# Own-token projections moved from a block of their own into the gaps between narrow products, in a kernel of one layer on eight cores

## The chip, the cores and the metric

The kernel runs on the 8 cores of one Trainium2 chip, as one program with a different slice of the input on each core. The time is the device time of the slowest core in microseconds (us). Cores 0 to 3 and 4 to 7 are the two dies. PE is the matrix engine, ACT the scalar engine, DVE the vector engine, POOL GpSimd, SP the engine that issues most loads.

## The reference

One layer over 512 tokens of width 2048, in float32:

```python
h = rms_norm(x, ln_mix)
proj = einsum('bsd,de->bse', h, w_in)            # 2048 -> 4 head groups
# ret: q k v g | gla: q k v g lr | sb: q k v | dn: qkv z b a
y = concat([silu(ret_g) * head_rms_norm(retention(ret_q, ret_k, ret_v)),
            silu(gla_g) * head_rms_norm(gla(gla_q, gla_k, gla_v, gate(gla_lr))),
            head_rms_norm(stick_breaking(sb_q, sb_k, sb_v)),
            silu(dn_z) * head_rms_norm(gated_deltanet(silu(conv(dn_qkv)), dn_b, dn_a))])
x = x + einsum('bse,ed->bsd', y, w_mix_out)
x = x + cross_attention(rms_norm(x), rms_norm(mem), w_q, w_kv, w_o)   # 256 memory tokens
x = x + squared_relu_mlp(rms_norm(x), w_up, w_down)                   # hidden 8192
return rms_norm(x, ln_final)
```

Each group has 4 heads of width 128. The delta network convolves q, k and v over 4 tokens before its SiLU.

## The kernel before

Each core owns 64 of the 512 tokens. Keys and values are needed of all earlier tokens, so every core computes them for 512 columns itself; queries and gates it needs for its own 64 tokens alone. Every float32 product is made of three or four products of rounded parts: a weight slab of 128 x 2048 lands in `w_raw`, ACT copies it rounded to `w_hi` (`split_hi`), DVE subtracts to get `w_lo` (`split_lo`), and only then can PE use both.

The first part of the program works through a list of slabs, `STREAM`, which sets the order on all engines.

- A **narrow** slab is 128 output columns of `w_in` over all 2048 rows. Its product (L558 to L560) is 48 matmuls of 512 token columns into one bank, and DVE evicts it with the token's scale into `kv` (`evict`, L1515). There are 31 of them, numbered by `n`: 0 is the small one (low-rank rows, beta, decay), the others are the keys and values of the heads.
- An **own** slab is 128 rows of the 4352 columns that are needed for own tokens only. Here the own tokens' activations (`own_st`, high and low part side by side, 128 columns) are the stationary operand, and the weights stream (L599). Quarter q = 0 has 2048 columns into four banks, q = 1 has 1280 into three. `prev_st` adds 16 earlier tokens for the delta convolution (L596). After a quarter ACT copies the banks (`own_copy`), and PE folds high and low rows together and turns the result (`own_fold`, L608). All 32 own slabs stand ahead of narrow slab 3.

The list before begins with narrow 0, three own, narrow 1, five own, narrow 2, then 24 own slabs, then narrow 3 to 30. Beside the slabs run **mixers**: generators on PE, ACT and DVE that yield at fixed points. `plan` says which mixer runs beside which slab. On PE a mixer takes one step after each group of three matmuls from the fourth on (`running and k >= 3`), up to `SEG`. On ACT and DVE a slab's turn is: split the next slab, then run the mixer's segment. Beside narrow slabs 4 to 19 run the four delta heads, four segments each; then four retention heads, two GLA pairs and four stick-breaking heads.

The delta mixer alternates between the engines. On DVE its segment 0 forms the decay and inverts 32 x 32 blocks (`dn_x`), on which PE's next step waits; segment 1 couples the blocks (`take_block_v`) and convolves the next head (`delta_conv`); segment 2 couples the larger halves (`take_v`); segment 3 carries the state over four tiles (`dn_st`, `dn_vn`) and ends in `y_out`.

There are three `w_raw` buffers and a fourth, `extra_raw`, used while own slabs run; two of `w_hi`. SP requests a slab when the last slab in its buffer is multiplied (`slab_mul`). Narrow products alternate between banks `G[0]` and `G[1]` from n = 4 on.

```python
narrow_ps = lambda n: G[1 if n < 4 else n % 2]
```

After the last slab SP waits for `slab_mul` of all slabs and loads the 208 wide slabs of 1 MB (mix output, cross-attention, MLP) through a ring of 13 buffers, since these share memory with the first part. That second part is not touched by the change.

Of the kernel before, what the change touches and what calls it, by code (L numbers as in the profile page):

```python
# [6 lines left out]
F32 = mybir.dt.float32  # L7
# [65 lines left out]

SEMS = """
# [3 lines left out]
dnq_sq dnq_l2 dn_sq dn_l2 gla_l bcast_rows bcast_ps dn_qk vt_ready dnq_ready dn_gram dn_tok dn_x dn_u dn_uev dn_v  # L78
# [5 lines left out]
score_low score_max score_exp pm_hi u_hi dve_chain gla_sums glaq_ready q_scales u_relu key_hi  # L84
# [3 lines left out]
def build(nc, x_cols, mem, positions, w_in, w_own, gla_w_up, dn_a_log, dn_dt_bias, w_mix_out, w_cross_q, w_key_t, w_value,  # L88
# [36 lines left out]
    PREV = 16  # L125
    HK = KT // 2


    dn_kv = lambda h: [(C_DN + (1 + t) * GW + h * P, 2 * (h % 2) + t) for t in range(2)]
# [5 lines left out]
    NARROW = [None, *dn_kv(0), *dn_kv(1), *ret_kv(0), *dn_kv(2), *ret_kv(1), *dn_kv(3), *ret_kv(2), *ret_kv(3),  # L135
              *gla_kv(0), *gla_kv(1), *sb_kv(0), *sb_kv(1), *sb_kv(2), *sb_kv(3)]
    KV_TILES = 14

    OWN_COLS = [4 * GW, 2 * GW + GW // 2]
    own_slabs = lambda q, a, b: [("own", q, k) for k in range(a, b)]  # L140
    STREAM = [("narrow", 0, 0), *own_slabs(0, 0, 3), ("narrow", 1, 0), *own_slabs(0, 3, HK), ("narrow", 2, 0),
              *own_slabs(0, HK, KT), *own_slabs(1, 0, KT), *(("narrow", n, 0) for n in range(3, len(NARROW)))]
    SLABS = len(STREAM)
    OWN_END = [STREAM.index(("own", q, KT - 1)) for q in range(2)]
    AFTER_OWN = OWN_END[1] + 1

    TAKE_OWN = OWN_END[0] + 4
    TAKE_SMALL = 4
# [5 lines left out]
    SLOT, LAST, USES = [], [], []  # L154
    for kind, _, _ in STREAM:
        latest = [max([w for w, s in enumerate(SLOT) if s == slot], default=-1) for slot in range(RAW)]
        slot = latest.index(min(latest if kind == "own" else latest[:RAW - 1]))
        LAST.append(latest[slot])
        USES.append(SLOT.count(slot) + 1)
        SLOT.append(slot)  # L160
# [22 lines left out]
    w_in_v = kview(w_in[0])  # L183
# [9 lines left out]
    with ExitStack() as ctx:  # L193
# [60 lines left out]
        with ExitStack() as scope:  # L254
            sb = alloc(scope)
            sb("above", [P, 2, KT, S])
            with ExitStack() as parts:
                w_raw = alloc(parts)("w_raw", [P, RAW - 1, SLAB])
            w_lo = sb("w_lo", [P, RAW - 1, SLAB], F32R)
# [3 lines left out]
            with ExitStack() as parts:  # L263
                sb = alloc(parts)
                sb("first_tiles", [P, 2, S])
                own_st = sb("own_st", [P, KT, 2, T], F32R)
                prev_st = sb("prev_st", [P, KT, 2, PREV], F32R)
                own_z = sb("own_z", [P, 4, S])
                prev_z = sb("prev_z", [2 * PREV, GW])
            sb = alloc(scope)  # L270
            kv = sb("kv", [P, KV_TILES, S])
            own = sb("own", [P, O_N, T])
            dnq = sb("dnq", [P, NH, PREV + T])
# [11 lines left out]
            fold_prev = sb("fold_prev", [2 * PREV, PREV])  # L285
# [10 lines left out]
            with ExitStack() as opening:  # L296
# [11 lines left out]
                with ExitStack() as parts:  # L308
                    extra_raw = alloc(parts)("extra_raw", [P, SLAB])
                extra_lo = sb("extra_lo", [P, SLAB], F32R)  # L310
            with ExitStack() as parts_dn:
# [7 lines left out]
                with ExitStack() as parts:  # L319
                    sb = alloc(parts)  # L320
                    own_tmp = sb("own_tmp", [P, NH * NH, T])
# [43 lines left out]
        own_tiles = lambda o: own[:, o:o + NH]  # L365

        OWN_PS = [[M[2], M[3], M[4], M[5]], [M[4], M[5], G[0]]]
# [1806 lines left out]
```

## Time and profile before

| | us |
|---|---|
| median of three runs | 1305.22 |
| the runs | 1303.86 to 1380.19 |
| profiled execution, device time | 1301.22 |
| its span on the slowest core (6) | 1299.5 |
| PE busy in the span | 1128.1 (87%) |
| DVE busy | 857.1 (66%) |
| ACT busy | 691.1 (53%) |

The share of busy time is an average over two parts that are limited by different things. The page's 40 slices show it: the DMA digits are 2 to 3 from about 200 to 600 us and 9 after that. All times in the text are from core 6 of the profiled execution.

### The profile page before, as it was taken

The numbers are of one execution on the slowest core, as the hardware profiler recorded it, in microseconds if no ns is written. First come the engines' busy times: TensorE is split into PE (matmuls) and PEld (weight loads), VectorE is DVE, ScalarE is ACT, GpSimd is POOL, SyncE is SP. The second block draws the span as 40 slices with busy tenths as digits, with TensorE's granted clock in tenths as the row PEclk, the third lists the DMA queues.
The fourth block names the chain that finished last, engine by engine and source line by source line (L and its number), as shares of the span: only waits on it lengthen the run. The fifth ranks groups of instructions, "written<-read, shape, count | busy, mean of one in ns | idle before, by whom it ended". The sixth has DMA issues, their size and how long they took to land.

```text
span 1299.5 us, 14750 instructions; the slowest of 8 cores (1285.3 to 1299.5 us)
## 1 busy us (share of the span) xinstructions
PE 1128.1 (87%) x6084; PEld 867.4 (67%) x6084; DVE 857.1 (66%) x862; ACT 691.1 (53%) x689; POOL 39.6 (3%) x119
## 2 busy tenths in 40 slices
PE   6976779999999999998587899998988987877765
PEld 3653557878787888887465699766866665544444
DVE  4658647585754344321678875888888887877776
ACT  6646552323231232232676775777777766666664
POOL 6000000000000300000000000000000000000000
PEclk9988879999999999899697998987888888989998
DMA  9456552232222232212999998799999999999992
GB/s 279 150 165 220 181 159 67 68 95 66 66 66 66 65 97 66 62 37 95 328 331 340 346 336 277 242 337 346 339 336 346 338 340 337 339 345 341 336 346 99
DMA packets 103701, 285.78 MB, mean 220 GB/s; under 512 B 9025, under 2 KB 70481, under 8 KB 74706
## 3 DMA queue, kind: packets, MB, share of 16 engines
q1 hardware_dynamic: 100960, 282.17, 66.3%
q10 hardware_dynamic: 2674, 2.67, 0.7%
q8 instruction: 48, 0.79, 0.2%
q14 instruction: 19, 0.16, 0.0%
HBM read 284.29 MB, written 0.52 MB: 219 GB/s over the span
## 4 chain that ended last, share of the span: by engine, by line
PE 60%; DMA 20%; DVE 11%; ACT 6%; issue 2%; another core or an unknown queue 1%; DVEq 0%; SPq 0%; ACTq 0%
DMA ring_raw<-in_w_mlp_down_dram 15%; PE slab_ps L558 10%; PE slab_ps L560 9%; PE slab_ps L559 9%; PE mix_ps L955 6%; DVE ring L1961 5%; PE mix_ps L952 5%; PE slab_ps L955 2%; DMA ring_raw<-in_w_mlp_up_dram 2%; PE mix_ps L965 2%; ACT ring_hi L1353 2%; ACT w_hi L1076 2%; PE slab_ps L965 2%; PE slab_ps L952 2%; DVE w_lo L1505 2%
## 5 line engine op out<-in xcount | busy, mean ns | idle before, releaser
L1961 DVE TENSOR_TENSOR ring<-ring_raw,ring_hi 128x2048 fp32r<-128x2048 f32 x208 | 468.3, 2287 | 83.7 <-ACT ring_hi L1353 83.2
L1353 ACT ACTIVATE ring_hi<-ring_raw 128x2048 fp32r<-128x2048 f32 x208 | 394.5, 1914 | 113.7 <-DMA ring_raw<-in_w_mlp_down_dram 68.0
L558 PE MATMUL slab_ps<-act_hi,w_hi 128*128 128x512 f32 (+1 forms) x496 | 213.5, 430 | 15.8 <-DVE act_lo L1535 11.7
L560 PE MATMUL slab_ps<-act_hi,w_lo 128*128 128x512 f32 (+1 forms) x496 | 198.0, 399 | 0.0
L559 PE MATMUL slab_ps<-act_lo,w_hi 128*128 128x512 f32 (+1 forms) x496 | 197.6, 398 | 0.0
L1505 DVE TENSOR_TENSOR w_lo<-w_raw,w_hi 128x2048 fp32r<-128x2048 f32 (+2 forms) x55 | 115.2, 2098 | 68.9 <-ACT w_hi L1076 62.1
L952 PE MATMUL mix_ps<-ring_hi,st 128*128 128x512 f32 x400 | 126.8, 432 | 17.5 <-issue 11.0
L955 PE MATMUL mix_ps<-ring,st 128*128 128x512 f32 x400 | 130.5, 441 | 9.0 <-DVE ring L1961 8.6
L1076 ACT ACTIVATE w_hi<-w_raw 128x2048 fp32r<-128x2048 f32 (+1 forms) x54 | 95.4, 1770 | 75.0 <-PE slab_ps L560 54.2
L558 PEld LDWEIGHTS slab_ps<-act_hi,w_hi 128*128 128x128 f32 (+1 forms) x496 | 94.6, 191 | 39.2 <-issue 15.9
L952 PEld LDWEIGHTS mix_ps<-ring_hi,st 128*128 128x128 f32 x400 | 84.7, 214 | 37.2 <-issue 11.1
L560 PEld LDWEIGHTS slab_ps<-act_hi,w_lo 128*128 128x128 f32 (+1 forms) x496 | 94.3, 190 | 22.5 <-issue 0.8
L955 PEld LDWEIGHTS mix_ps<-ring,st 128*128 128x128 f32 x400 | 81.1, 213 | 40.0 <-DVE ring L1961 25.1
L559 PEld LDWEIGHTS slab_ps<-act_lo,w_hi 128*128 128x128 f32 (+1 forms) x496 | 94.9, 191 | 16.3 <-issue 1.5
L955 PE MATMUL slab_ps<-ring,u_st 128*128 128x512 f32 x128 | 47.8, 456 | 45.9 <-DVE ring L1961 45.8
L955 PEld LDWEIGHTS slab_ps<-ring,u_st 128*128 128x128 f32 x128 | 20.5, 196 | 72.0 <-DVE ring L1961 71.3
L1515 DVE TENSOR_TENSOR kv<-slab_ps,rstd 128x512 f32<-128x512 f32 x30 | 20.7, 691 | 64.4 <-PE slab_ps L560 64.4
L952 PE MATMUL slab_ps<-ring_hi,st 128*128 128x512 f32 x112 | 41.1, 453 | 19.1 <-DVE st L2093 8.3
L955 PE MATMUL slab_ps<-ring,st 128*128 128x512 f32 x112 | 42.8, 467 | 6.9 <-DVE ring L1961 6.5
L952 PE MATMUL slab_ps<-ring_hi,u_st 128*128 128x512 f32 x128 | 43.1, 419 | 6.1 <-ACT ring_hi L1353 5.3
L1097 ACT ACTIVATE sq<-mix_ps 128x64 f32<-128x64 f32 x16 | 3.6, 224 | 74.5 <-PE mix_ps L640 34.6
L952 PE MATMUL mix_ps<-ring_hi,u_st 128*128 128x512 f32 x128 | 41.5, 407 | 0.0
(398 smaller groups left out, 1399.0 us busy)
## 6 DMA issues: line engine op xcount, KB each, us to landing
ring_raw<-in_w_mlp_up_dram SPq DMA_DIRECT2D x64, 1024.0 KB, 24.0
ring_raw<-in_w_mlp_down_dram SPq DMA_DIRECT2D x64, 1024.0 KB, 33.7
w_raw<-in_w_in_dram SPq DMA_DIRECT2D x30, 1024.0 KB, 5.7
ring_raw<-in_w_mix_out_dram SPq DMA_DIRECT2D x16, 1024.0 KB, 29.3
ring_raw<-in_w_cross_q_dram SPq DMA_DIRECT2D x16, 1024.0 KB, 33.2
ring_raw<-in_w_key_t_dram SPq DMA_DIRECT2D x16, 1024.0 KB, 23.7
ring_raw<-in_w_value_dram SPq DMA_DIRECT2D x16, 1024.0 KB, 20.8
ring_raw<-in_w_cross_o_dram SPq DMA_DIRECT2D x16, 1024.0 KB, 12.2
```

Of the source, the lines that this page charges most:

```text
L558: mm(ps, wh, xh, start=first, stop=False)
L559: mm(ps, wh, xl, start=False, stop=False)
L560: return mm(ps, wl, xh, start=False, stop=last)
L952: mm(wide(e, b)[:], stationary(e, i, b), ring_hi[:, g % HI, b * S:(b + 1) * S], start=i == 0, stop=False)
L955: last = mm(wide(e, b)[:], stationary(e, i, b), ring[g % RING][:, b * S:(b + 1) * S], start=False, stop=i == SIZE[e] - 1)
L965: last = mm(folded_half(e, h)[:, k % HK], z[:, k // 4, k % 4 * P:(k % 4 + 1) * P], fold_rows[:], start=True, stop=True)
L1076: fn(w_hi[:, w % HI1, 0:n], raw_slab(w)[:, 0:n], ACT.Copy).then_inc(on["slab_hi"], 1)
L1097: fn(sq[:], chunk(M[0], 0), ACT.Square).then_inc(on["sq_ready"], 1)
L1353: fn(ring_hi[:, g % HI], ring_raw[g % RING][:], ACT.Copy).then_inc(on["wide_hi"], 1)
L1505: tt(lo_slab(w)[:, 0:n], raw_slab(w)[:, 0:n], f32(w_hi[:, w % HI1, 0:n]), ALU.subtract).then_inc(on["slab_lo"], 1)
L1515: tt(kv[:, NARROW[n][1]], narrow_ps(n)[:], rstd[:], ALU.mult).then_inc(on["slab_out"], 1)
L1961: tt(ring[g % RING][:], ring_raw[g % RING][:], f32(ring_hi[:, g % HI]), ALU.subtract).then_inc(on["wide_lo"], 1)
```

## The change

The own slabs are cut another way and placed elsewhere, the four delta queries are computed with the weights as the stationary operand, and the five mixers of the opening become one, `prelude`.

```diff
+GROUP_TILES = {"dnz": 4, "retq": 4, "retg": 4, "glaq": 2, "glag": 4, "sbq": 4}
+def first_stream(narrows, nh):
+    own = [("own", g, j) for g, tiles in GROUP_TILES.items() for j in range(tiles)]
+    own_z, rest = own[:4], own[4:]
+    stream = [("narrow", 0, 0), ("narrow", 1, 0), *(("query", h, 0) for h in range(nh)), ("narrow", 2, 0), *own_z]
+    for n in range(3, narrows):
+        stream.append(("narrow", n, 0))
+        if n - 3 < len(rest):
+            stream.append(rest[n - 3])
+    return stream
...
-    PREV = 16
+    PREV = 4
...
-    RAW, HI1 = 4, 2
+    RAW, HI1 = 3, 3
...
-        narrow_ps = lambda n: G[1 if n < 4 else n % 2]
+        narrow_ps = lambda n: G[0 if n == 0 else 1 if n <= LAST_SHARED else (n - LAST_SHARED + 1) % 2]
...
             for w in range(1, SLABS):
-                if LAST[w] >= 0:
-                    sp.wait_ge(on["slab_mul"], LAST[w] + 1)
...
+                if w >= RAW:
+                    sp.wait_ge(on["slab_mul"], w - RAW + 1)
+                sp.dma_start(raw_slab(w), w_first[w * P:(w + 1) * P]).then_inc(raw_in[SLOT[w]], 16)
...
             def narrow(w, n, mixer):
...
+                    if k == FOLD_AT:
+                        for g in GROUPS:
+                            if w == GROUP_LAST[g] + 1:
+                                group_fold(g)
...
+            def query_product(w, h, mixer):
+                for k in range(KT):
+                    mm(query_ps(h), wh[:, k], own_st[:, k], start=k == 0, stop=False)
+                    last = mm(query_ps(h), wl[:, k], own_st[:, k], start=False, stop=k == KT - 1)
...
+            def own_product(w, g, j, mixer):
+                at = GROUPS.index(g)
+                n = GROUP_TILES[g] * P
+                per = SLAB // n
+                if j == 0:
+                    if at:
+                        pe.wait_ge(on["own_out"], 1 + at)
+                for ready, src in (("slab_hi", w_hi[:, w % HI1]), ("slab_lo", lo_slab(w))):
+                    pe.wait_ge(on[ready], w + 1)
+                    for kk in range(per):
+                        k = per * j + kk
+                        last = mm(G[0][:, 0:n], own_st[:, k, 0:2 * T], src[:, kk * n:(kk + 1) * n],
+                                  start=k == 0 and ready == "slab_hi", stop=k == KT - 1 and ready == "slab_lo")
...
+            def group_fold(g):
+                pe.wait_ge(on["own_copied"], GROUPS.index(g) + 1)
+                for i in range(GROUP_TILES[g]):
+                    last = mm(chunk(G[0], i), own_z[:, i * P:(i + 1) * P], fold_rows[:], start=True, stop=True)
...
             for w in range(SLABS + 1):
...
-                if w + 1 < SLABS:
+                if w + 1 < SLABS and not (w and own_after(w - 1)):
                     split_lo(w + 1)
-                run_segment(mixer)
+                goes_on = run_hop(mixer)
+                for g in GROUPS:
+                    if w == GROUP_LAST[g] + 1:
+                        take_group(g)
+                if w < SLABS and own_after(w):
+                    split_lo(w + 2)
+                if goes_on:
+                    run_segment(mixer)
```

The stream has 57 slabs instead of 63: narrow 0 and 1, four query slabs, narrow 2, the four dnz slabs, narrow 3, and from there one own slab after each narrow one up to narrow 20. Own slabs are whole slabs of 1 MB: four steps of 128 rows by 512 columns (for glaq eight by 256), 8 (16) matmuls into the one bank `G[0]`; after the last slab of a group ACT copies the bank, and PE folds the group inside the next narrow product. All narrow products up to 20 (`LAST_SHARED`) use the one bank `G[1]`. A query slab is 32 matmuls of 136 columns. The weights of the first part come laid out slab by slab (`w_first`), each 1 MB in one piece. On ACT and DVE the slab after the next is split in the middle of a mixer's segment, at a second `HOP`.

SP, the loads of the first part, in the program before (`slab_mul` is the count of multiplied slabs; `extra_raw` is the fourth buffer):

```order
L457 DMA w_raw<-in_w_own_dram 128x2048 x2
L457 DMA extra_raw<-in_w_own_dram 128x2048
L453 DMA w_raw<-in_w_in_dram 128x16x128 [waits slab_mul]
L457 DMA w_raw<-in_w_own_dram 128x2048 [waits slab_mul] x2
L457 DMA extra_raw<-in_w_own_dram 128x2048 [waits slab_mul]
```

And in the changed program, from the same place on:

```order
L472 DMA w_raw<-in_w_first_dram 128x2048 [waits slab_mul] x54
L480 DMA ring_raw<-in_w_mix_out_dram 128x2048 [waits slab_mul]
L480 DMA ring_raw<-in_w_mix_out_dram 128x2048 x12
```

Loads of two forms and four buffers became one row of loads, each waiting for the slab three places ahead.

DVE, segment 1 of the first delta head, before (the eviction, the block coupling, the split of the next slab, rows, the second coupling, the convolution, the third coupling):

```order
L1515 TENSOR_TENSOR kv<-slab_ps,rstd 128x512 [waits slab_mul]
L1822 TENSOR_TENSOR blk_xt<-blk_xt,mix_ps 128x32x2 [waits dn_v,dn_x,slab_out]
L1824 STREAM_TRANSPOSE blk_x<-blk_xt 128x128 [waits dve_chain]
L1505 TENSOR_TENSOR w_lo<-w_raw,w_hi 128x2048 [waits slab_hi]
L1734 TENSOR_SCALAR dn_rows<-rows,ident 4x512 x2
L1737 SCALAR_TENSOR_TENSOR dn_rows<-rows,ident,dn_rows 4x512 [waits dve_chain]
L1737 SCALAR_TENSOR_TENSOR dn_rows<-rows,ident,dn_rows 4x512
L1822 TENSOR_TENSOR blk_xt<-blk_xt,mix_ps 128x16x4 [waits dn_v,dn_x,dn_qg]
L1824 STREAM_TRANSPOSE blk_x<-blk_xt 128x128 [waits dve_chain]
L1715 TENSOR_SCALAR dn_c<-kv,convs 128x512 [waits slab_out]
```

The same segment in the changed program:

```order
L1522 TENSOR_TENSOR kv<-slab_ps,rstd 128x512 [waits slab_mul]
L1671 TENSOR_TENSOR own<-own,own_z 128x256 [waits own_sig,slab_out]
L1798 TENSOR_TENSOR blk_xt<-blk_xt,mix_ps 128x32x2 [waits dn_v,dn_x]
L1800 STREAM_TRANSPOSE blk_x<-blk_xt 128x128 [waits dve_chain]
L1512 TENSOR_TENSOR w_lo<-w_raw,w_hi 128x2048 [waits slab_hi]
L1734 TENSOR_SCALAR dn_rows<-rows,ident 4x512 x2
L1737 SCALAR_TENSOR_TENSOR dn_rows<-rows,ident,dn_rows 4x512 [waits dve_chain]
L1737 SCALAR_TENSOR_TENSOR dn_rows<-rows,ident,dn_rows 4x512
L1798 TENSOR_TENSOR blk_xt<-blk_xt,mix_ps 128x16x4 [waits dn_v,dn_x,dn_qg]
L1800 STREAM_TRANSPOSE blk_x<-blk_xt 128x128 [waits dve_chain]
L1512 TENSOR_TENSOR w_lo<-w_raw,w_hi 128x2048 [waits slab_hi]
L1715 TENSOR_SCALAR dn_c<-kv,convs 128x512 [waits slab_out]
```

A second split (L1512, last row but one) stands between the second coupling and the convolution; the first now belongs to an own slab. L1671 is the gate of the dnz group.

## Rows read from the trace of the kernel before

**Rows 1.** Windows: stretch, length, PE, PEld, DVE, ACT, POOL busy, clock, DMA, GB/s

```profile
0.00:197.60 197.60, 149.03 (x559) 100.36 (x560) 122.18 (x132) 110.93 (x128) 23.55 (x76) 0.90 0.61 189
197.60:608.70 411.10, 410.53 (x3080) 335.36 (x3078) 207.01 (x405) 117.80 (x202) 15.78 (x42) 0.98 0.25 65
608.70:1299.50 690.80, 568.57 (x2448) 431.66 (x2446) 527.86 (x327) 462.32 (x359) 0.24 (x1) 0.88 0.94 321
```

**Rows 2.** Timeline of SP's queue: start, length, instruction

```profile
608.03 7.45 SPq L468 DMA_DIRECT2D ring_raw<-in_w_mix_out_dram  x13
```

**Rows 3.** Timeline of PE in one delta head

```profile
269.41 0.39 PE L560 MATMUL slab_ps<-act_hi,w_lo 128*128 128x512 f32 x1
...
270.09 0.39 PE L560 MATMUL slab_ps<-act_hi,w_lo 128*128 128x512 f32 x1
270.41 0.44 PE L743 MATMUL mix_ps<-blk_x,dn_wt 32*32 32x16 f32 x32
...
280.96 0.44 PE L743 MATMUL mix_ps<-blk_x,dn_wt 32*32 32x16 f32 x32
...
285.01 0.36 PE L743 MATMUL mix_ps<-blk_x,dn_wt 32*32 32x16 f32 x22
...
310.61 0.38 PE L804 MATMUL mix_ps<-dn_st,dn_wt 128*128 128x128 f32 x2
```

**Rows 4.** Timeline of DVE; in brackets the idle time ahead and its releaser

```profile
197.58 0.69 DVE L1515 TENSOR_TENSOR kv<-slab_ps,rstd 128x512 f32<-128x512 f32 x1 [0.64 <-PE slab_ps L560]
...
267.94 0.30 DVE L1800 STREAM_TRANSPOSE blk_x<-blk_xt 128x128 f32<-128x128 f32 x1
...
270.96 0.21 DVE L1812 TENSOR_TENSOR dn_qg<-own,dn_gb 128x64 f32<-128x64 f32 x1
...
279.62 0.31 DVE L1824 STREAM_TRANSPOSE blk_x<-blk_xt 128x128 f32<-128x128 f32 x1
...
283.74 0.31 DVE L1824 STREAM_TRANSPOSE blk_x<-blk_xt 128x128 f32<-128x128 f32 x1
...
305.75 0.69 DVE L1515 TENSOR_TENSOR kv<-slab_ps,rstd 128x512 f32<-128x512 f32 x1 [4.85 <-PE slab_ps L560]
307.83 2.29 DVE L1505 TENSOR_TENSOR w_lo<-w_raw,w_hi 128x2048 fp32r<-128x2048 f32 x1 [1.39 <-ACT w_hi L1076]
```

**Rows 5.** The chain that ended last, in order of time, opening and fold

```profile
25.36 5.15 PE mix_ps L655 x12
...
184.99 2.18 PE mix_ps L608 x20
```

**Rows 6.** Timeline of ACT at the start of the same delta head

```profile
258.37 1.92 ACT L1076 ACTIVATE w_hi<-w_raw 128x2048 fp32r<-128x2048 f32 x1 [0.90 <-PE slab_ps L560]
```

**Rows 7.** Windows of DVE alone: stretch, length, DVE busy (instructions), clock, DMA, GB/s

```profile
50.47:56.51 6.04, 5.72 (x11) 1.00 0.01 1
65.22:72.27 7.05, 6.68 (x7) 0.95 0.93 263
98.35:101.65 3.30, 3.16 (x7) 1.00 0.86 251
103.90:106.94 3.04, 2.92 (x5) 0.80 0.78 218
```

**Rows 8.** DMA issues: size, median us from issue to landing

```profile
w_raw<-in_w_in_dram SPq DMA_DIRECT2D x30, 1024.0 KB, 5.7
...
w_raw<-in_w_own_dram SPq DMA_DIRECT2D x12, 1024.0 KB, 5.1
w_raw<-in_w_own_dram SPq DMA_DIRECT2D x12, 640.0 KB, 4.5
```

**Rows 9.** Windows: a stretch at half clock, columns as in rows 1

```profile
71.60:81.90 10.30, 6.86 (x24) 4.64 (x23) 7.27 (x5) 2.71 (x4) 0.00 (x0) 0.50 0.50 174
```

**Rows 10.** Timelines of DVE and of PE in a retention head

```profile
473.91 0.69 DVE L1701 TENSOR_TENSOR ret_k<-ret_k,ret_t 128x512 f32<-128x512 f32 x1
...
474.72 1.04 PE L634 MATMUL mix_ps<-own,ret_k 128*128 128x64 f32 x8
```

More of the change, by code:

```diff
@@ L401, in build, with plan @@
         of_heads = lambda t: t.rearrange("p (h t) -> p h t", t=T)
-        def plan(opening, tables, delta_first, own_first, own_post, delta, retention, gla, stick):
+        def plan(prelude, delta, retention, gla, stick):
             beside = {}
@@ L573, in narrow @@
                 wl = lo_slab(w)[:, 0:KT * size].rearrange("p (k n) -> p k n", k=KT)
-                running = mixer is not None and n > 0
+                running = mixer is not None and w >= PRELUDE
                 for k in range(KT):
@@ new lines, in prelude, with take_queries @@
+                yield SEG
+            def take_queries():
+                for h in range(NH):
+                    dve.wait_ge(on["dnq_low"], h + 1)
+                    chain.put(tt(dnq[:, h, PREV:], query_ps(h)[:, 0:T], query_low[:, h, 0:T], ALU.add))
+                chain.link(tt(dnq[:, :, 0:PREV], query_low[:, :, T:T + PREV], query_low[:, :, T + PREV:], ALU.add))
+                chain.link(tt(dnq[:], dnq[:], rstd[:, BEFORE - PREV:].unsqueeze(1).broadcast_to([P, NH, PREV + T]), ALU.mult))
+                v.tensor_copy(cols[0:1, 28:29], cols[0:1, 30:31]).then_inc(on["own_out"], 1)
@@ L1940, in stick @@
                 yield SEG
-            beside = plan(opening(), tables(), delta_first(), own_first(), own_post(), delta, retention, gla, stick)
+            beside = plan(prelude(), delta, retention, gla, stick)
             for w in range(SLABS + 1):
                 mixer = beside.get(w) if w < SLABS else stick(NH - 1)
-                if w == TAKE_SMALL or w > 1 and STREAM[w - 1][0] == "narrow":
-                    n = 0 if w == TAKE_SMALL else STREAM[w - 1][1]
+                if w > 1 and STREAM[w - 1][0] == "narrow":
+                    n = STREAM[w - 1][1]
                     evict(n)
@@ L2150 @@
     laid["w_small"] = w_small.reshape(-1, P, w_small.shape[1]).transpose(1, 0, 2).reshape(P, -1)
[L2153 to L2156 removed]
+    narrow, queries, groups = first_columns(inner, head, rank)
+    slabs = [_np.zeros((P, w_in.shape[0]), w_in.dtype)]
+    for kind, which, piece in first_stream(len(narrow), head)[1:]:
+        if kind == "own":
+            n = GROUP_TILES[which] * P
+            rows = w_in.shape[0] // n * P
+            block = w_in[piece * rows:(piece + 1) * rows, groups[which]:groups[which] + n]
+        else:
+            at = narrow[which][0] if kind == "narrow" else queries[which]
+            block = w_in[:, at:at + P]
+        slabs.append(block.reshape(-1, P, block.shape[1]).transpose(1, 0, 2).reshape(P, -1))
+    laid["w_first"] = _np.concatenate(slabs)
     freq = (10000.0 ** (-_np.arange(0, P, 2) / P)).astype(_np.float32)
```

544 lines of the change are left out of this document (243 added, 301 removed).

## The prediction

> **What bounds the kernel now.** I read the windows first, then each engine's timeline. [rows 1] cuts the span in three. From 0 to 197.6 us PE is busy 149 us, at a mean clock of 0.90. From 197.6 to 608.7 it is busy without a break (410.5 of 411.1 us), while DVE is busy half and DMA a quarter of the time. From 608.7 to the end the DMA engines are 94% busy at 321 GB/s. [rows 2] shows what ties the last part to the middle: the sync queue issues the first 13 loads of the ring at 608.03, when the last slab is multiplied. The last part (691 us) is the same code before and after, limited by transfers, so I let it keep its length: the sum is when the last slab is done, 608.0 now.
>
> In the middle part a narrow slab costs 48 matmuls at 0.227 us (three from 269.41 to 270.09, [rows 3]), 10.9 us, and the rest of the 15.2 us per slab (410.4 us for the 27 narrow products from 197.58 to 608.0) is mixer work on PE itself.
>
> **The opening: what goes.** The 32 own slabs leave the stretch ahead of narrow product 4, which starts at 197.6 (eviction of product 3, [rows 4]). What stays there is a chain over three engines, and I walk it. PE: the total of squares starts at 25.2 and takes 0.86 us for each of 16 matmuls (12 pieces in 5.15 us of steps, [rows 5], where a float32 matmul is two pieces): 39.0, positions 0.9, narrow product 1 then to 50.9. ACT has rstd at 40.6 and the high part of slab 2 at 42.5 (1.92 us, [rows 6]); DVE its low part at 44.8 (2.29 us, [rows 4]). DVE then evicts product 0 (0.7) and does in one row what now stands in two: range reduction 6.0 us and decay rows 7.05 us [rows 7]; 58.6. It evicts product 1 (0.7) and only then makes the low part of slab 3: 61.6. PE idles from about 54 to there. After it come one convolution (3.3), slab 4 (2.3), ret_dec and rows (0.7 and 3.04), slab 5, a product of 0.7, slab 6: 76.0 [rows 7]. Narrow product 2 runs 76 to 87.
>
> Query products lie beside this. A query slab is 32 matmuls of 136 columns: by columns 32 x 0.06 = 1.9 us, by the full step of a 512-column one 7.3 us. I take 3, as a 64-column float32 fold takes 0.22 in two pieces [rows 5], 0.11 each; only the last one touches the path, by 0 to 4 us.
>
> Slab 9 can be requested when slab 6 is done, at 87.2, because now three buffers serve everything. A 1 MB own slab lands after 5.1 us [rows 8]: 92.3, high part 94.2, low part 96.5, convolution 99.8, slab 10 102.1, GLA decay 2.5, slab 11 106.8. Narrow product 3 then runs to 117.9, the fold of the dnz group (0.9) and the query norm follow, ACT's rsqrt and DVE's scaling and group take to 120.9; ACT only then makes the high part of slab 13 and DVE the low one, 124.0, and evicts product 3. **Narrow product 4 starts at 125 instead of 197.6.** PE stands idle at five places there for 2 to 7 us. Today such idling is followed by stretches at half clock (0.50 in 71.6 to 81.9, [rows 9]), in which a matmul steps by 0.43 instead of 0.23. I charge 4 us for it: 129. Term: **-68.5 us**.
>
> **The middle: what comes.** Seventeen own slabs follow product 4, each 8 matmuls of 512 columns (or 16 of 256): 17 x 8 x 0.227 = 31 us. Folds: 18 tiles at 0.218 us (10 in 2.18, [rows 5]) = 3.9 us. PE is full there, so all 35 us are on the path. Term: **+35 us**.
>
> **The middle: who becomes late.** Today a narrow slab is loaded while the product ahead of it runs, so it is there when the next begins. After the change, three buffers mean that slab w+1 is requested when slab w-2 ends; narrow and own slabs alternate, so w-2 is the previous narrow product and the own slab between lasts only 1.85 us. With E the end of that product: landed E+5.15, high part E+7.1, low part E+9.4; the next narrow product starts at E+1.85. Its low part is thus ready 7.5 us into the product, where today it is 4.4 (ready at 310.1 in a product that starts with the eviction at 305.75, [rows 4]): 3.1 us later, and everything of DVE's mixer queued behind it. Then a second split of 2.29 us stands in the middle of each segment (order rows, second place). What slack is there? I compare when DVE delivers and when PE needs it, in the delta head whose first product starts at about 258.2 (the end of the one ahead lets ACT go at 258.37, [rows 6]):
> - Segment 0: block inverse delivered 268.24 [rows 4], needed at 269.7 (one k step of 0.68 ahead of its use at 270.41, [rows 3]): slack 1.5. Stall 3.1 - 1.5 = 1.6.
> - End of segment 0: DVE ends its chain 13.0 us into the product today (271.2), after it 3.1 + 2.3 later, 18.4, eviction 19.1. All products up to 20 now share one bank, so the next one waits for it. PE reaches it at 14.3 + 1.6 + 0.35 + 1.85 = 18.1. Stall 1.0. Today two banks alternate and this wait has no counterpart.
> - Segment 1: delivered 279.93, needed 280.28: slack 0.35. The stall of 1.0 just ahead lets the transfer catch up, so 3.1 - 1.0 - 0.3 = 1.8. The second split then stands ahead of the convolution, whose end (today 0.3 us early: 284.05 against 284.33) gates the next block: stall 2.0.
> - Segment 2: DVE idles before its eviction today (from 300.9 to 305.75), slack covers nearly all: 0.1.
> - Segment 3: low part 310.1, first state right behind it, needed at 310.6: slack 0.3. Stall 2.8.
> Sum 9.3 a head. Heads 0 to 2: 28, less 1.6 since slabs 13 and 14 land early; head 3 has no next head to convolve: 5.4. Two retention segments, whose scores wait for ret_k with no slack at all (474.60 delivered, used at 474.72, [rows 10]): 3.1 each. Term: **+38 us**. I add 4 us for half clock after the longest of these stalls, since the nearest row ([rows 9]) shows it after idling of 4 us and more and the stalls are 1 to 3: low end 0, high end as in the third rival.
>
> Bounds of the landing time: the 640 KB loads take 4.5 us [rows 8]; with that a head loses 7.4 us instead of 9.3 and the term is 30. With 5.7, the narrow slab's median [rows 8], it is 46. The Trainium skill (DMA: Bandwidth & Descriptors, "Anatomy of one DMA") gives a fixed part of 2.0 us plus bytes by 436 GB/s, so 4.4 us for 1 MB, an estimate by that page for another path of issue; by it the term would be some 29 and the forecast 1301. The row of 5.1, which this trace has for the same size and queue, is measured with other loads in flight, as they will be here, so I stay with it.
>
> **Sum.** -68.5 + 35 + 38 + 4 = **+8.5 us**. The profiled execution took 1301.2 us (span 1299.5); 1310 follows. Its time is 4 us under the median of 1305.2 of the runs shown, so against the median 1310 is +0.3%. Timing here tells about 2% from no change; this is no change. The opening gives back 68 us and the middle takes it all, half as work that was only moved, half as stalls.
>
> **Rivals.**
> *The late slabs cost nothing* (chance 0.2). If DVE and ACT recover in the slack of segments 2 and 3, and transfers land near 4 us, only 8 to 10 us of stalls remain: -68.5 + 35 + 9 = -25, so 1276. For it: DVE is busy only 207 of 411 us [rows 1]. Against: the slack at four places of a head is 0.3 to 1.5 us, and the delay is one of latency, not of load.
> *Slower: half clock after each stall* (0.12). If every stall of 1 to 3 us in the middle is followed by a half-clock stretch of 3.4 to 6.9 us (as [rows 9] has after idling), each costs 1.7 to 3.4 us more; at 16 stalls of over 1 us that is 40, less about 12 that late DVE work then gains: +36, 1338. It decides from about 10 such stretches on. For it: the last part runs at a mean clock of 0.88 with PE 82% busy [rows 1]. Against: in the middle part PE would still be busy nine tenths. The Trainium skill (TensorE: Matmul & The Clock Gate, "HAM oscillation") says that a loop of short bursts with waits on DMA keeps falling back to the half clock; that page's rule would favour this rival.
> *Slower: the opening stays long* (0.12). If products 1 to 3 run at half clock, they take 20.5 us instead of 10.9; two of them fully so would add 19 and give 1329. For it: 0.90 in the present opening, with five or more such stretches. Against: after the change most of that opening is DVE's chain, which does not feel PE's clock.
> *It doesn't do what it says* (0.03): the last part stretches by what is gained, as a transfer-bound part could if the ring started on a busier chip; nothing in the rows points to it.
> My forecast, stalls of 25 to 45 us, has 0.53: 1297 to 1318.
>
> **Chances and range.** Faster by over 2% (under 1279): most of the first rival, 0.16. Slower by over 2% (over 1331): most of the third and a third of the fourth case, 0.15. Same: 0.69. The range that leaves out 2 in 10 reaches into both: 1272 to 1336.
>
> **What would show it.** In the changed profile: product 4 begins near 125 to 130 (if over 140, the opening step is wrong). The last slab ends near 617, and the first ring load is issued there. The split of an own slab's low part starts 7 us after the previous narrow product's end, with DVE waiting for ACT and ACT for the DMA of w_raw; today ACT waits there for PE. PE has gaps of 1 to 3 us at the block inverse, at the first state and ahead of narrow products, about five a head, and its busy share in the middle falls to about nine tenths. The period of a delta head of four narrow products grows from about 61 us to about 77. If it is 68, the stalls are absent and the first rival has it; if over 82 with a clock under 0.9 there, the second. What would make me wrong most easily is the landing time of a slab and the number of half-clock stretches.

## The result, and the profile after

The changed kernel took 1318.72 us (median of 4 runs, 1315.05 to 1320.73) beside 1304.54 us of the kernel before on the same chip: ratio 1.0115, 95% interval 1.008 to 1.0149. Timed a second time it was 1.0167 (1.0144 to 1.0191). It is slower by 1 to 2%, which at a threshold of 2% still counts as no change. The ratios leave out executions in which the cores of one die ran at a lower granted clock and took longer; medians and ranges have them in.

The rows below are from core 1, the slowest of the profiled execution (1315.05 us, span 1313.3). On this core the kernel before has its last slab at 611.6 us and a span of 1294.4, so I compare with core 1 of before and not with core 6 as ahead of the prediction. The three parts of the changed kernel, cut at the eviction of product 3 and at the last slab, answering to [rows 1]:

```profile
0.00:135.80 135.80, 105.75 (x418) 78.02 (x418) 79.13 (x101) 72.74 (x100) 21.97 (x75) 0.87 0.43 144
135.80:628.10 492.30, 459.15 (x3263) 370.52 (x3264) 247.69 (x436) 153.34 (x232) 15.88 (x42) 0.96 0.25 90
628.10:1313.30 685.20, 556.98 (x2453) 413.01 (x2452) 528.55 (x327) 461.98 (x359) 0.24 (x1) 0.93 0.94 323
```

And the kernel before, core 1, cut at the same places:

```profile
0.00:201.60 201.60, 150.33 (x559) 102.51 (x560) 122.15 (x131) 111.13 (x128) 24.38 (x76) 0.88 0.59 186
201.60:611.60 410.00, 409.42 (x3075) 334.11 (x3073) 206.42 (x405) 118.03 (x202) 15.76 (x42) 0.98 0.25 65
611.60:1294.40 682.80, 553.71 (x2454) 410.36 (x2452) 528.36 (x327) 462.29 (x359) 0.24 (x1) 0.93 0.95 325
```

The opening is 65.8 us shorter, the middle 82.3 longer, the last part 2.4 longer: +18.9. In the mean over the eight cores of the two profiles it is -64.0, +80.1 and -2.4, together +13.7 us, and the medians of the runs are 14.2 us apart; core 1 alone shows a little too much. The last part is not quite as fixed as assumed: on core 1 it takes 681 to 686 us in nine of the thirteen profiles of this document, and 688 to 695 in fourth_buffer, behind_hop, short_own_low and filled_gap, the four that were run together. So the middles and last slabs below say more than the totals. The ring starts when the last slab is multiplied, as in [rows 2]:

```profile
628.06 15.35 SPq L480 DMA_DIRECT2D ring_raw<-in_w_mix_out_dram  x13
```

What PE waited for in the middle, by the waits of PE from 135.8 to 628.1 us (what waits, for what, us in total, times, longest). L1775 is the block inverse, L1800 the coupling of blocks, L1857 the first and later states, L1700 the retention key, L1522 the eviction, that is the shared bank:

```profile
PE mix_ps L803 <- DVE dn_st L1857: 9.6, 4, 3.1
PE slab_ps L568 <- DVE blk_x L1800: 7.2, 5, 2.5
PE slab_ps L568 <- DVE blk_x L1775: 6.8, 3, 2.7
PE mix_ps L652 <- DVE ret_k L1700: 6.2, 2, 3.6
PE slab_ps L568 <- DVE kv L1522: 2.9, 3, 1.9
PE mix_ps L791 <- DVE dn_xt L1820: 0.5, 1, 0.5
PE mix_ps L773 <- ACT dn_uu L1274: 0.5, 2, 0.4
PE slab_ps L568 <- ACT blk_u L1274: 0.5, 1, 0.5
```

Together 34 us. In the kernel before the same view of core 1 has a single line:

```profile
PE mix_ps L874 <- DVE gla_ql L1917: 0.6, 2, 0.3
```

Where the waits come from is seen at the start of a delta head. Timeline of ACT, then of DVE, then of PE, the columns as in [rows 3], [rows 4] and [rows 6]:

```profile
221.23 1.91 ACT L1075 ACTIVATE w_hi<-w_raw 128x2048 fp32r<-128x2048 f32 x1 [6.09 <-DMA w_raw<-in_w_first_dram]
```

```profile
215.48 0.68 DVE L1522 TENSOR_TENSOR kv<-slab_ps,rstd 128x512 f32<-128x512 f32 x1
223.25 2.29 DVE L1512 TENSOR_TENSOR w_lo<-w_raw,w_hi 128x2048 fp32r<-128x2048 f32 x1 [7.08 <-ACT w_hi L1075]
```

```profile
231.15 0.50 PE L568 MATMUL slab_ps<-act_hi,w_hi 128*128 128x512 f32 x1 [2.69 <-DVE blk_x L1775]
236.98 0.47 PE L568 MATMUL slab_ps<-act_hi,w_hi 128*128 128x512 f32 x1 [0.51 <-DVE kv L1522]
246.56 0.50 PE L568 MATMUL slab_ps<-act_hi,w_hi 128*128 128x512 f32 x1 [2.01 <-DVE blk_x L1800]
```

The product ahead ends at 215.48 and lets the own slab be requested. ACT waits for the DMA until 221.23, DVE for ACT until 223.25, and the block inverse behind it in DVE's queue holds PE for 2.69 us. In [rows 6] ACT stood there waiting for PE, and in [rows 4] the low part was on its way 2.1 us after the eviction, not 7.8. The loads of the first part (DMA issues, as [rows 8]) land after 5.9 us in the median on this core, and after 4.8 to 5.9 on the eight cores (mean 5.2):

```profile
w_raw<-in_w_first_dram SPq DMA_DIRECT2D x56, 1024.0 KB, 5.9
```

The opening has its own story. Low parts of slabs 3 to 6 on DVE, the high part of slab 6 on ACT, the start of the second query product and that of narrow product 2 on PE (timelines), and then the window of the last three query products:

```profile
60.51 2.29 DVE L1512 TENSOR_TENSOR w_lo<-w_raw,w_hi 128x2048 fp32r<-128x2048 f32 x1
65.94 2.28 DVE L1512 TENSOR_TENSOR w_lo<-w_raw,w_hi 128x2048 fp32r<-128x2048 f32 x1
72.06 2.29 DVE L1512 TENSOR_TENSOR w_lo<-w_raw,w_hi 128x2048 fp32r<-128x2048 f32 x1
79.03 2.29 DVE L1512 TENSOR_TENSOR w_lo<-w_raw,w_hi 128x2048 fp32r<-128x2048 f32 x1 [4.07 <-ACT w_hi L1075]
77.09 1.91 ACT L1075 ACTIVATE w_hi<-w_raw 128x2048 fp32r<-128x2048 f32 x1 [7.27 <-DMA w_raw<-in_w_first_dram]
62.86 0.48 PE L607 MATMUL mix_ps<-own_st,w_hi 128*128 128x136 f32 x1 [6.72 <-DVE w_lo L1512]
84.14 0.73 PE L568 MATMUL slab_ps<-act_hi,w_hi 128*128 128x512 f32 x1
```

```profile
62.86:86.40 23.54, 23.54 (x110) 22.91 (x111) 15.67 (x16) 8.66 (x13) 0.00 (x0) 0.50 0.24 90
```

DVE's chain up to slab 5 is within 1.2 us of the forecast one. PE, after a pause of 6.7 us, ran at half clock from 62.9 to 86.4, so that a query product took 6.8 us instead of the 3 I had put down. Slab 6 is late because its buffer came free late: its request waited for the first of them. But PE came later still. It had three query products to do, one behind the other, with 21.3 us from the start of the first to the start of narrow product 2 at 84.14, and the low part of slab 6 was ready at 81.3. Product 2 was done at 96.4 where the forecast chain had 87.2, and product 4 began at 135.8 where it had 125 ahead of its 4 us for half clock: most of the difference is there already. Product 3 is evicted, and product 4 begins, at 135.8 instead of 201.6; the mean over the eight cores is 135.7 (133.8 to 137.0) instead of 199.7.

### The profile page after: what moved, and what is told of

It is laid out like the page before. It is cut to its first block, busy times and chain, and to the rows that moved or that the text cites. A ratio compares the mean times of both kernels' runs of the same rounds, so it can differ in the third digit from the quotient of the medians.

```text
span 1313.3 us, 14842 instructions; the slowest of 8 cores (1297.5 to 1313.3 us)
## 1 busy us (share of the span) xinstructions
PE 1121.9 (85%) x6132; PEld 861.5 (66%) x6132; DVE 855.4 (65%) x862; ACT 688.1 (52%) x691; POOL 38.1 (3%) x118
## 4 chain that ended last, share of the span: by engine, by line
PE 40%; DMA 26%; DVE 24%; ACT 7%; issue 3%; another core or an unknown queue 1%; DVEq 0%; SPq 0%; ACTq 0%
DMA ring_raw<-in_w_mlp_down_dram 15%; DVE ring L1951 14%; DMA w_raw<-in_w_first_dram 7%; PE slab_ps L568 7%; PE slab_ps L570 6%; PE slab_ps L569 6%; DVE w_lo L1512 3%; PE mix_ps L954 3%; ACT w_hi L1075 2%; ACT ring_hi L1360 2%; DMA ring_raw<-in_w_mlp_up_dram 2%; PE mix_ps L964 2%; PE slab_ps L964 2%; PE mix_ps L951 1%; DMA mem_n<-in_mem_dram 1%
## 5 line engine op out<-in xcount | busy, mean ns | idle before, releaser
L568 PE MATMUL slab_ps<-act_hi,w_hi 128*128 128x512 f32 (+1 forms) x496 | 217.4, 438 | 33.9 <-DVE act_lo L1542 13.0
L1512 DVE TENSOR_TENSOR w_lo<-w_raw,w_hi 128x2048 fp32r<-128x2048 f32 (+1 forms) x57 | 129.3, 2269 | 131.7 <-ACT w_hi L1075 123.6
L570 PE MATMUL slab_ps<-act_hi,w_lo 128*128 128x512 f32 (+1 forms) x496 | 201.0, 405 | 0.0
L569 PE MATMUL slab_ps<-act_lo,w_hi 128*128 128x512 f32 (+1 forms) x496 | 200.8, 405 | 0.0
L1075 ACT ACTIVATE w_hi<-w_raw 128x2048 fp32r<-128x2048 f32 x56 | 106.9, 1909 | 116.9 <-DMA w_raw<-in_w_first_dram 116.8
L954 PE MATMUL mix_ps<-ring,st 128*128 128x512 f32 x400 | 125.7, 427 | 11.6 <-DVE ring L1951 8.6
L951 PE MATMUL mix_ps<-ring_hi,st 128*128 128x512 f32 x400 | 121.5, 416 | 14.6 <-issue 8.1
L954 PEld LDWEIGHTS mix_ps<-ring,st 128*128 128x128 f32 x400 | 76.2, 201 | 48.0 <-DVE ring L1951 33.5
L951 PEld LDWEIGHTS mix_ps<-ring_hi,st 128*128 128x128 f32 x400 | 79.1, 201 | 34.5 <-issue 8.5
L1522 DVE TENSOR_TENSOR kv<-slab_ps,rstd 128x512 f32<-128x512 f32 x30 | 20.7, 689 | 46.7 <-PE slab_ps L570 46.5
L951 PE MATMUL mix_ps<-ring_hi,u_st 128*128 128x512 f32 x128 | 40.6, 399 | 0.0
L954 PE MATMUL mix_ps<-ring,u_st 128*128 128x512 f32 x128 | 40.5, 398 | 0.0
```

Of the source, the lines that this page charges most:

```text
L568: mm(ps, wh, xh, start=first, stop=False)
L569: mm(ps, wh, xl, start=False, stop=False)
L570: return mm(ps, wl, xh, start=False, stop=last)
L951: mm(wide(e, b)[:], stationary(e, i, b), ring_hi[:, g % HI, b * S:(b + 1) * S], start=i == 0, stop=False)
L954: last = mm(wide(e, b)[:], stationary(e, i, b), ring[g % RING][:, b * S:(b + 1) * S], start=False, stop=i == SIZE[e] - 1)
L1075: fn(w_hi[:, w % HI1, 0:n], raw_slab(w)[:, 0:n], ACT.Copy).then_inc(on["slab_hi"], 1)
```

## The experiments

Eleven further runs in three groups. The kernel before was timed in each and had a median of 1304.81, 1297.39 and 1296.54 us, so the ratios to it are what is compared. Core 1 of each profiled execution:

| kernel | ratio to before (95%) | product 3 evicted | middle | last slab |
|---|---|---|---|---|
| before | 1 | 201.6 | 410.0 | 611.6 |
| changed | 1.0115 (1.008 to 1.0149) | 135.8 | 492.3 | 628.1 |
| changed, again | 1.0167 (1.0144 to 1.0191) | 135.1 | 494.6 | 629.7 |
| fourth_buffer | 0.9839 (0.9769 to 0.991) | 133.6 | 452.4 | 586.0 |
| four_full | 0.9854 (0.9796 to 0.9913) | 133.4 | 447.5 | 580.9 |
| four_full, again | 0.9834 (0.9814 to 0.9854) | 134.5 | 452.5 | 587.0 |
| later_request | 1.0547 (1.051 to 1.0585) | 135.3 | 532.9 | 668.2 |
| behind_hop | 1.0117 (1.0089 to 1.0146) | 140.2 | 487.2 | 627.4 |
| short_own_low | 0.9966 (0.9952 to 0.9979) | 135.1 | 471.7 | 606.8 |
| four_no_own | 0.9764 (0.9723 to 0.9804) | 136.0 | 449.8 | 585.8 |
| filled_gap | 1.0116 (1.0078 to 1.0154) | 134.8 | 487.6 | 622.4 |
| four_full_filled | 0.9757 (0.9737 to 0.9777) | 130.2 | 447.6 | 577.8 |
| the same, again | 0.9776 (0.9754 to 0.9797) | 126.2 | 449.4 | 575.6 |

**Is it the third buffer?** My theory was that a slab requested three places ahead comes too late; the rival, that the second split and the one bank make the stalls.

```diff
-    RAW, HI1 = 3, 3
+    RAW, HI1 = 4, 3
+    LO_KT = 12
+    lo_at = lambda k: k if k < LO_KT else k - 4
...
-                    last = hi_lo(..., act_hi[:, k], act_lo[:, k], k == 0, k == KT - 1)
+                    last = hi_lo(..., act_hi[:, k], act_lo[:, lo_at(k)], k == 0, k == KT - 1)
```

> The changed kernel with four buffers for loads instead of three. The 8 KB a partition for it come from the low part of the activations: it is kept for 12 of the 16 row tiles, and the products of the last four use the low part of four tiles before, so that PE's work is the same and the low part of a quarter of the rows is not what it should be. Late-request theory (mine): in the middle part each own slab is then there when ACT comes to it, its low part is ready some 4 us after the previous product's end instead of 9.4, and the stalls at the block inverse, at the first state and in the retention heads go; the convolution's stall and the bank's stay. The middle shrinks from 492 us by 25 to 30, the opening by 5 to 10 as slabs 6 to 9 no longer wait for their transfer: total 1280 to 1290. Rival, the load of the second split and the one bank make the stalls: middle unchanged within 8 us, only the opening gains, total 1305 to 1315.

The middle lost 40 us on core 1, even more than expected, and the kernel is now faster than the one before, by 1 to 2%. The opening gained 2 us, less than I expected. That part of the low products is left out could in principle have been the reason, so the next kernel leaves nothing out: `KV_TILES` is 12 and two tiles `kv_late` lie in the memory of the delta heads, and `retention` makes its decay itself:

```diff
+                fn(ret_dec[:], dist[:].rearrange("p j t -> p (j t)"), ACT.Exp, scale=LOG_GAMMA[hd]).then_inc(
+                    on["ret_dec"], 1)
```

> The changed kernel with four buffers for loads and nothing left out: the room comes from two tiles of keys and values that now lie where the delta heads' tiles were, and from the retention decay, which is made per head beside the head (one ACT row each) and no longer in the opening. Late-request theory: as the run with a fourth buffer before, middle part of 450 to 460 us instead of 492, last slab near 586 on core 1, total 1276 to 1284, and the four cheaper rows in the opening give 0 to 3 us more. Rival: that run gained by something else, the missing low part above all; then this one stands at 1305 to 1320.

It has the same middle, 447.5 us. PE's waits there (133.4 to 580.9 us, columns as above) and its windows:

```profile
PE slab_ps L571 <- DVE blk_x L1800: 4.3, 3, 1.9
PE slab_ps L571 <- DVE kv L1522: 1.9, 1, 1.9
```

```profile
0.00:133.40 133.40, 105.65 (x418) 77.86 (x418) 78.15 (x100) 71.76 (x96) 23.48 (x74) 0.86 0.47 155
133.40:580.90 447.50, 442.32 (x3263) 362.31 (x3263) 247.52 (x435) 153.93 (x237) 17.04 (x43) 0.99 0.27 97
580.90:1266.60 685.70, 553.34 (x2454) 409.60 (x2453) 528.67 (x327) 461.91 (x359) 0.24 (x1) 0.93 0.95 323
```

The waits at the block inverse, at the states and at the retention keys are gone; second splits and shared bank are still there and cost 6 us together. And the same 3263 matmuls keep PE busy for 442.3 us instead of 459.2, at a clock of 0.99 instead of 0.96. Of the 45 us between the two middles, 28 were idle time and 17 the lower clock. In the mean over the eight cores it is 40 us, 26 and 14.

> The kernel of four full buffers once more, since its first interval was wide. Late-request theory: middle 447 to 450 us on all cores, 0.970 to 0.985 of the kernel before, 3% under the changed kernel. Rival, that its gain lies within the scatter of runs: above 0.99.

> The changed kernel itself, to stand beside the next two in the same rounds. Both theories: 1.008 to 1.015 of the kernel before; the middle part 484 to 492 us on all cores.

The main point held: 1.67% over the kernel before for three buffers and 1.66% under it for four, 3.3% apart, side by side. The details did not all hold. The changed kernel's 1.0167 is above the 1.015 given for it, and its middles run from 481.6 to 498.5 us over the cores, not from 484 to 492. The middles of four buffers run from 447.4 to 452.5, with one core at 458.8, not from 447 to 450; on that core PE is idle for 5.5 us only and the clock is 0.96.

**The other way round.** If the request's date is the cause, a later one must cost more.

```diff
-                    sp.wait_ge(on["slab_mul"], w - RAW + 1)
+                    late = STREAM[w][0] == "own" and w > PRELUDE
+                    sp.wait_ge(on["slab_mul"], w - RAW + 1 + late)
```

> The changed kernel, three buffers, where the request of each own slab behind narrow product 3 waits for one product more, the own product before: 1.85 us later; same work otherwise. Late-request theory: each stall of that sort grows by up to 1.85 us (three a head in full, one in part, both retention heads), 6 to 7 a head and 3.7: the middle grows by 22 to 32 us and the total is 1340 to 1350. Rival, the load of the second split and the bank: at most 8 us more, under 1327.

It cost more than I expected: 1366.45 us, 1.0547, by the ratios 49 to 56 us over the changed kernel. PE's waits in the middle:

```profile
PE mix_ps L804 <- DVE dn_st L1858: 16.0, 4, 4.5
PE slab_ps L569 <- DVE blk_x L1776: 10.8, 3, 4.1
PE slab_ps L569 <- ACT blk_u L1275: 10.0, 4, 3.3
PE mix_ps L653 <- DVE ret_k L1701: 6.4, 2, 4.7
PE mix_ps L774 <- ACT dn_uu L1275: 6.0, 4, 1.6
PE slab_ps L569 <- DVE blk_x L1801: 5.7, 5, 1.7
PE slab_ps L569 <- DVE kv L1523: 2.1, 2, 1.9
```

and its window:

```profile
135.30:668.20 532.90, 476.91 (x3263) 383.21 (x3263) 247.08 (x436) 152.78 (x232) 15.01 (x42) 0.93 0.23 85
```

The middle grew by 40.6 us, not by the 22 to 32 expected, and the total is over the 1340 to 1350. Of this 23 us are idle time (56.0 against 33.1) and 18 the clock, 0.93, with PE busy for 476.9 us on the same matmuls: my expectation had left the clock out. The states wait 1.6 us more each, near the 1.85 of the delay, and the block inverses 1.3; the retention keys, for which I had expected the full delay, wait no longer than before (6.4 us for two), and the couplings less. New are 10 us behind ACT's small copies `blk_u`: ACT too stands at the load, and what is queued behind it there had slack before.

**Which engine's queue carries it?** Two kernels. In the first the own slab's split stands behind the hop, beside the second one:

```diff
-                if w + 1 < SLABS and not (w and own_after(w - 1)):
+                late = w < SLABS and own_after(w) and w + 1 >= PRELUDE
+                if w + 1 < SLABS and not (w and own_after(w - 1)) and not late:
                     split_lo(w + 1)
                 goes_on = run_hop(mixer)
+                if late:
+                    split_lo(w + 1)
```

> The changed kernel with the split of the own slab moved from the start of a segment to the place of the second split, on ACT and DVE, so that both splits stand together there; same work, same loads. Late-request theory: DVE's first chain of each segment no longer waits for the transfer, so the stalls at the block inverse, at the first state and at the retention heads' keys go (4.4 a head, 6 for retention), and the doubled split in segment 1 adds 1 to 2.5 us a head: total 10 to 20 us less, 1299 to 1309. If DVE's load and not the wait makes the stalls, they only change places: 1315 to 1325.

My expectation failed: 1321.14 us, ratio 1.0117, which is in the range that I had given for DVE's load as the cause. Its waits:

```profile
PE slab_ps L568 <- DVE blk_x L1803: 11.3, 4, 3.6
PE slab_ps L568 <- DVE kv L1525: 6.4, 7, 1.9
PE mix_ps L791 <- DVE dn_xt L1823: 6.2, 3, 2.1
PE mix_ps L652 <- DVE ret_k L1703: 2.4, 1, 2.4
PE mix_ps L658 <- DVE ret_w L1706: 2.2, 1, 2.2
```

As foreseen, the block inverse (L1778 here) and the states no longer wait. But the 4.6 us of two splits in a row make the couplings, the larger halves (`dn_xt`) and the bank late instead: 28.5 us for 34. The waits have changed places, as the rival had it, so this run by itself does not part lateness from load. In the second kernel DVE does nearly nothing for the own slab:

```diff
-                n = slab_width(w)
+                n = slab_width(w) if STREAM[w][0] != "own" or w < PRELUDE else P
...
-                for ready, src in (("slab_hi", ...), ("slab_lo", lo_slab(w))):
+                for ready, src in (("slab_hi", ...), ("slab_lo", lo_slab(w) if w < PRELUDE else w_hi[:, w % HI1])):
```

> The changed kernel where DVE makes the low part of only 128 of the 2048 columns of each own slab behind narrow product 3, and the own product uses the high part twice; it leaves out the low part of those weights, with the same work on PE. It saves DVE some 2.2 us in each of 17 segments but leaves the loads as they are. Late-request theory: the mixer work behind the split then comes at 1 us late instead of 3.1, each stall of that sort shrinks by 1 to 2.1 us, about 5.5 a head and 4 in two retention heads: 20 to 26 us less, 1293 to 1299. If the shared bank or half clock made most of the stalls: 5 to 10 us less, 1308 to 1314.

Its middle is 20.6 us shorter, and the late-request theory gave 20 to 26 for the whole; the ratio is 0.015 (19 us) under the changed kernel's, and 1300.28 us just above the range. So load on DVE matters too, where the slab is late: with four buffers the same splits are done in full, and the waits at the block inverse, the states and the retention keys are gone all the same.

**The price of the moved work.** Own products cut to 2 matmuls:

```diff
+                        if w >= PRELUDE and (kk if ready == "slab_hi" else kk < per - 1):
+                            continue
```

> The kernel of four full buffers where each own slab behind narrow product 3 is multiplied by 2 matmuls instead of 8 (or 16): it leaves out most of the own products, and keeps loads, splits, copies and folds. Price of the moved work by my sum: 17 slabs x 6 x 0.227 = 23 us (29 with the 16 of the two glaq slabs counted in full), all on the path: 1252 to 1258. Rival, with PE's cover gone DVE and the bank are next and take part of it back: 10 to 18 us less only, 1262 to 1270.

It took 1266.71 us, in the range of the rival and outside mine. Core 3 (middle 449.5 us in four_full, PE busy 444.4, clock 0.99) shows it at the same clock:

```profile
132.50:564.70 432.20, 421.62 (x3145) 341.48 (x3145) 247.38 (x436) 154.07 (x237) 17.53 (x43) 0.99 0.27 101
```

PE is busy 22.8 us less. My sum for the matmuls left out is 15 slabs x 6 x 0.227 = 20.4, and for the two glaq slabs 28 of half the width, 3.2, together 23.6: the price per matmul was right. The middle is 17.3 us shorter only; 5.5 come back as idle time, mostly at the bank, as the rival had it:

```profile
PE slab_ps L571 <- DVE kv L1524: 8.3, 10, 3.3
PE slab_ps L571 <- DVE blk_x L1802: 4.6, 4, 1.9
```

Cores 0 and 1 of the same run lost most of the gain or all of it (445.6 and 449.8), at a clock of 0.94 and 0.93 in the middle. In the mean over the eight cores the middle is 10.2 us shorter, and the ratio is 0.007 to 0.009 (9 to 12 us) under that of four_full.

**The opening and the clock.** Matmuls into the free bank that nobody reads, in the first pause of PE:

```diff
+            def filler():
+                pe.wait_ge(on["slab_out"], 1)
+                for i in range(FILL):
+                    mm(G[0][:], act_hi[:, 0, 0:P], act_hi[:, 0], start=True, stop=True)
```

> The changed kernel with 26 matmuls of 512 columns that nobody reads, put behind the first query product, where PE stands idle for 6.7 us. Half-clock theory: the stretch at half clock from 59 to 87 us follows that idle time; with it filled the query products take 3.6 us instead of 6.8, narrow product 2 runs at full clock, narrow product 4 starts 6 to 8 us sooner (near 129), and the whole is 5 to 8 us shorter, near 1312. Rival, transfers and DVE's chain set the opening whatever the clock: product 4 starts within 2 us of 136 and the total stays at 1317 to 1320.

The rival's numbers came: product 3 is evicted at 132.5 to 136.1 us over the cores, 1.7 us sooner in the mean, and the ratio is that of the changed kernel. Its mechanism is not shown by that, as the clock did not stay up: it fell at about 72 us, ahead of the last query product. The start of narrow product 2 on core 1, and the window around it, where the changed kernel has a clock of 0.71:

```profile
82.96 0.73 PE L569 MATMUL slab_ps<-act_hi,w_hi 128*128 128x512 f32 x1
50.00:97.50 47.50, 45.11 (x231) 39.48 (x230) 37.33 (x50) 23.44 (x33) 0.00 (x0) 0.82 0.31 112
```

Product 2 again begins right behind a query product at half clock, and 4.4 us after its low part was ready at 78.5. ACT waited for the transfers of slabs 7 and 8 as before. The next kernel fills all three pauses, with four buffers:

> The kernel of four full buffers with 24, 6 and 9 matmuls of 512 columns that nobody reads behind query products 0, 1 and 2, so that PE has no pause there. With four buffers the transfers no longer follow PE closely in the opening, so here PE's clock should count: the query products and narrow product 2 at full clock save 6 to 9 us up to the eviction of product 3, and the total is 1270 to 1276. Rival, ACT's and DVE's chain behind slab 6 sets the opening, or the clock falls anyway: less than 2 us gained.

> Four full buffers and the pauses between the query products filled, once more. If full clock in the opening is what the fillers bring, product 3 is evicted at 125 to 130 us again instead of 133 to 135 and the ratio is 0.004 to 0.008 under that of the four buffers alone; if their first difference was chance, the two ratios agree within 0.002.

The start of narrow product 2, and the window from 50 to 97.5 us, core 6, without and with fillers:

```profile
83.25 0.73 PE L571 MATMUL slab_ps<-act_hi,w_hi 128*128 128x512 f32 x1
50.00:97.50 47.50, 40.76 (x197) 36.43 (x195) 34.72 (x46) 20.25 (x26) 0.00 (x0) 0.71 0.33 114
```

```profile
76.98 0.44 PE L572 MATMUL slab_ps<-act_hi,w_hi 128*128 128x512 f32 x1
50.00:97.50 47.50, 44.94 (x260) 37.12 (x258) 38.13 (x49) 27.39 (x34) 0.00 (x0) 1.00 0.47 162
```

The clock is 1.00 instead of 0.71 (on cores 0 and 1 it is 0.93) and product 3 is evicted at 125.2 us; over the cores at 125.2 to 130.2 (mean 127.0), and 132.7 to 134.8 (mean 133.7) without. The second time the mean was 126.6, and the ratio 0.006 under that of the four buffers alone, as expected.

So it was the clock that held this stretch. In the mean over the cores narrow product 2 begins at 83.1 us in the changed kernel and at 83.5 with four buffers, where ACT waits for no transfer there: up to this point the fourth buffer gives nothing, and its 2 us come behind it. It begins at 81.9 with the first pause filled and at 78.3 with all three filled. Three buffers with all three pauses filled were not run, so how much of the 6.7 us the fillers would give without the fourth buffer stays open. With both this is the fastest version, 1265.87 us, under the 1270 to 1276 expected and 2.4% (2.2 to 2.6) under the kernel before.

## Where the prediction was right, and its two mis-sized terms

1310 was forecast against 1305.22 (+0.4%), 1318.7 was measured (+1.2%, and +1.7% the second time), inside the range of 1272 to 1336 and just above the 1297 to 1318 of the main case. The forecast was added up from the profiled 1301.2 us, 4 us under the median; the change itself was put at +8.5 us, and the medians are 14.2 apart. The case held: the opening gives back some 65 us, and the middle takes them all and more.

- *Last part untouched*: held, 682.8 and 685.2 us on core 1, 684.5 and 682.1 in the mean over the cores.
- *Opening, -68.5*: -65.8 on core 1, -64.0 in the mean over the cores. Product 4 began at 136 us, not in the 125 to 130 given as its mark, so this step missed in size. What failed in it is the term of the query products, 3 us each, of which only the last was to touch the path, by 0 to 4 us. At half clock each took 6.8, and three of them in a row, not DVE's chain, held PE from 62.9 us on, so that narrow product 2 began at 84.1 instead of 76. The request of slab 6 came at 70 us instead of 65, which this hid. [rows 9] had shown 512-column matmuls at half clock at 0.43 instead of 0.23 us; 4 us for all of the half clock were too few.
- *Moved work, +35*: held, by four_no_own to 0.8 us in 23.6. In four_full, at nearly the clock of before, PE is busy 33 us more than in the kernel before (442.3 against 409.4).
- *Who becomes late, +38*: the step and its places held; idle time grew by 33 (by 30 in the mean over the cores). The term itself has a slip: the last head went in with 5.4, where its own list without the convolution gives 7.3. Keys of the retention heads: 3.1 each forecast, 6.2 for two measured. States 2.8 each: 9.6 for four. Block inverse 1.6 each: 6.8 in three. Coupling and convolution 3.8 a head: 7.2 in all, less, perhaps since the waits ahead of them let DVE catch up more than I allowed. Bank 1.0 a head: 2.9. The landing time was 5.9 us on this core, over the upper bound of 5.7, but 4.8 to 5.9 over the cores, with a mean of 5.2, so the 5.1 that I took was right for the program as a whole. The Trainium skill (DMA: Bandwidth & Descriptors, "Anatomy of one DMA") gives 4.4 for it, an estimate for another path of issue: the measurement is 0.4 to 1.5 us above it.
- *Half clock in the middle, +4*: 17 measured, 14 in the mean over the cores. This is the largest miss. I had left waits of 1 to 3 us out of it, since the nearest row had half clock after longer idling; here the mean clock is 0.70 from 245 to 250 us, where the third of the waits shown above ends (2.7, 0.5 and 2.0 us). The delta heads took 79.7, 79.8 and 83.1 us for the forecast 77, and the head without a successor 73.2.
- *Rivals*: that late slabs cost nothing is refuted, by the waits and by four_full. The half-clock rival named a mechanism that is there, at less than half of its price of 36 (the 3.4 us at the lower end of its stretches stands in no row); in later_request it is 35 us. The rival of a long opening named the cause of the 7 us there, at less than half of its 19: its counter-argument, that the opening is mostly DVE's chain, did not hold from 62.9 to 84.1. The Trainium skill (TensorE: Matmul & The Clock Gate, "HAM oscillation") says that a loop of short bursts with waits on DMA keeps bringing the clock down; the mean clock of the middle, 0.99, 0.96 and 0.93 with 5, 33 and 56 us of idle time, goes the same way.

On core 1 the sum came out 10 us low: 3 in the opening, 5 in the middle (17 instead of 4 for the clock, less 6 by which the stalls and 2 by which the matmuls stayed below their terms) and 2 in the last part. In the mean over the cores it came out 5 us low: 4.5 in the opening and 3 in the middle, less 2.4 in the last part.

## What to carry to other kernels

When slabs of two kinds alternate, count a buffer's date and not the number of buffers: request, landing, both splits, and what is queued behind them, against the end of the short product between. Work moved off an opening into a full middle costs little more than its matmuls if its loads stay early; here a fourth buffer of 8 KB a partition turned a loss of 1 to 2% into a gain of about 1.6%. And look whether a trial removed what it was meant to remove: filling the first of three pauses left PE at half clock behind the next, and so looked like proof that the clock did not matter.

## What the hardware showed that I had not expected

- Waits of PE and its clock went together. With the same 3263 matmuls PE on core 1 was idle for 5.2, 33.1 and 56.0 us and busy for 442.3, 459.2 and 476.9: beside each further microsecond of waiting, in pieces of up to 4.5 us, stood another 0.6 to 0.8 of lost clock (0.55 to 0.8 in the mean over the cores). Waits are not all of it: on cores 4 and 5 of fourth_buffer PE was idle for 3.2 and 3.6 us and busy for 459.3 and 458.6, at a clock of 0.94.
- Less work on PE did not make the clock better: on core 1 of four_no_own it was 0.93 from 135 to 577.5 us, with 9.4 us idle, and in four_full 0.99 with 4.3. As cores 4 and 5 of fourth_buffer show the same with all of the work, the cause is open.
- The loads in one contiguous piece of 1 MB landed little sooner than those in 512-byte rows, or no sooner: medians of 4.8 to 5.9 us over the cores in the changed kernel and 5.2 to 6.3 in four_full, beside 5.7 to 5.9 before.
